# The first two expert quads of a transformer pair: TensorE's down and gate products moved ahead of the shared expert's

## The chip, the cores and the metric

The kernel runs on one core of one Trainium2 chip. The metric is the time of one execution on the device in microseconds (us), as the median of several runs. Engines are named as the profile names them: PE is TensorE, DVE is VectorE, ACT is ScalarE, POOL is GpSimd and SP is SyncE.

## The reference, cut to what matters

Two transformer blocks follow each other over 256 tokens of 1024 features. The first ends in a mixture of 32 experts beside one shared expert; the second is a recurrent block with attention and a wide MLP. Only the mixture is touched here:

```python
def hier_moe(h, ...):
    t = h.reshape(-1, d)                                   # 256 x 1024
    ...                                                    # router: weights of 2 experts per token -> combine
    a = jnp.einsum('nd,edf->nef', t, w_gate)               # 32 experts, D_FF = 256
    b = jnp.einsum('nd,edf->nef', t, w_up)
    hid = jax.nn.silu(a) * b * combine[:, :, None]
    routed = jnp.einsum('nef,efd->nd', hid, w_down)
    shared = (jax.nn.silu(t @ w_sh_gate) * (t @ w_sh_up)) @ w_sh_down
    return (routed + shared).reshape(bsz, slen, d)
```

Everything is float32. Each of an expert's three matrices is 1 MB (1024 KB), so the experts' weights are 96 slabs of 1 MB.

## The kernel before, in words

The experts are worked in eight **quads** of four. A quad has 12 slabs: four gate slabs, four up slabs, four down slabs. They stand in a ring of 12 places (with two more aside). Slab n is loaded by `expert_slabs`: SyncE issues the even ones and GpSimd the odd ones, both at line 442, and each first waits until `expert_slab_used` says that the slab 12 before it has been used. TensorE raises that count by four at the end of each group of expert products. The count reached at the end of quad 0's up product lets the up slabs of quad 1 be issued, the end of quad 0's down product the down slabs of quad 1, the end of quad 1's gate product the gate slabs of quad 2, and so on: **each group of products releases a batch of four slabs**, those of the same group in the quad after it (quad 0's gate product releases two, the last of quad 1's gate slabs).

For one quad TensorE does, by names in the code:

- `gather`: products of the tokens with a 0/1 selection matrix, which pick the tokens of the quad's experts (line 2191 in the trace). ScalarE and VectorE copy its result out of PSUM with a gain (`gathered`, `gathered_first`), and that copy is the operand of the expert products.
- `gate_or_up`: 64 records of line 2215 for the gate and 64 for the up product. Both halves lie in PSUM bank 1.
- ScalarE's `silu_of` (line 928) and then VectorE's `hidden_of` (line 1551) make the hidden values from them. `turn_hidden` (line 2222) transposes these on TensorE, VectorE's `turned_hidden` (line 1556) copies them out, and `down` (line 2229) makes the rows.
- `combine_rows` (line 2236) adds the rows, weighted, to the sums in banks 4 to 7. `turn_weights` (line 2282) transposes the combining weights.

The **shared expert** is woven in. `shared_unit(0)` and `(1)` are its gate product, before the first quad. `shared_unit(2)` and `(3)` are its up product, 24 matmuls each (lines 2169 to 2171). VectorE multiplies the two into `sact` and raises `sh_hidden` (line 1569). TensorE transposes them (line 2273), ScalarE and VectorE split them in high and low parts (`split("shared", ...)`), and the shared down product (lines 2064 to 2066, 24 matmuls here) opens the sums in banks 4 to 7.

Nothing schedules this: each engine runs its instructions in the order in which they are written, and waits on semaphores (`wait_ge`). So the order of the code around the change is what sets the order of the work. On VectorE the order ahead of `hidden_of(0)` is: `gathered_first(0)`, `gathered_first(1)` (line 1522), the routing weights (lines 1536 to 1543), `weigh` (line 1496), `select` for the next quads (line 1487). `gathered_first(1)` waits for the second `gather_first` of TensorE. Gathers of quads 2 and 3 go four at a time into bank 0, two chunks in each: `gather(1, (0, 1), 0, ...)`, `(2, 3)`, `(4, 5)`, `(6, 7)`, and each waits until the one before it has been copied out, by ScalarE and VectorE in turns.

Of the kernel before, what the change touches and what calls it, by code (L numbers as in the profile page):

```python
# [17 lines left out]
P = 128  # L18
# [5 lines left out]
TT = S // P  # L24
# [7 lines left out]
GROUPS, EPG, EXPERTS, FF = 4, 8, 32, 256  # L32
CAP = 32
QUAD = 4
QUADS = EXPERTS // QUAD
SLOTS = QUAD * CAP
# [14 lines left out]
NB = 4  # L51
# [65 lines left out]
SP_AT, _ = offsets(SPLITS)  # L117
# [5 lines left out]
def build(nc, A, out):  # L123

    ctx = ExitStack()
    with ctx:
# [7 lines left out]
        def const(name):  # L134
# [6 lines left out]
            scalar=("meta_std", "router_high", "mix_std", "group_exp", "pair_exp", "lambda_exp"),  # L141
            tensor=("angles", "kpe_swapped", "mix_sums", "routed", "ranks", "expert_totals"))

        def mark(name):

            engine = next(e for e, names in MARKS.items() if name in names)
            return ev(f"{engine}_mark"), MARKS[engine].index(name) + 1
# [12 lines left out]
        def ev(name):  # L160

            if name not in made:
                made[name] = ctx.enter_context(nc.semaphore(name))
            return made[name]
# [985 lines left out]
        def _(dve):  # L1150
            v = nc.vector
# [395 lines left out]
            def hidden_of(q):  # L1547

                dve.wait_ge(ev("expert_slab_used"), q * RING + 2 * QUAD)
                dve.wait_ge(ev("silu_done"), q + 1)  # L1550
                v.tensor_tensor(hid, gact, ps[:, 1, FF:2 * FF], ALU.mult).then_inc(ev("hidden_ready"), 1)  # L1551

            def turned_hidden(q):

                dve.wait_ge(ev("hidden_turned"), q + 1)
                v.tensor_copy(hidT, ps[:, 2, 0:FF].rearrange("p (f s) -> p f s", f=2)).then_inc(ev("hidT_ready"), 1)

            def rows_of(q):

                dve.wait_ge(ev("expert_slab_used"), (q + 1) * RING)  # L1560
                if q:
                    dve.wait_ge(ev("combined"), q)
                v.tensor_copy(yrow[:, 512:D], ps[:, 3, :]).then_inc(ev("rows_by_vector"), 1)

            hidden_of(0)
            dve.wait_ge(ev("unit_used"), u0 + 4)
            for t in range(TT):
                dve.wait_ge(ev("sh_gate"), t + 1)
                v.scalar_tensor_tensor(out=sact[:, t, :], in0=ps[:, (3, 0)[t], 0:FF], scalar=st(5, t), in1=sact[:, t, :],
                                       op0=ALU.mult, op1=ALU.mult).then_inc(ev("sh_hidden"), 1)  # L1570
            turned_hidden(0)
            rows_of(0)
            split("shared", make_hidden, ch(HL, 0, 2), S, ch(HH, 0, 2))
            gathered(5, 1, 2, 0)

# [305 lines left out]
        def _(pe):  # L1881
# [176 lines left out]
            def used_after(last):  # L2058
                last.then_inc(ev("unit_used"), 1)
# [100 lines left out]
            def shared_unit(k, c0=0, c1=4):  # L2160
                pe.wait_ge(ev("unit_split"), u0 + k + 1)
                up, j = divmod(k, 2)
                b = (u0 + k) % NB
                for c in range(4 * j + c0, 4 * j + c1):
                    w = slice((c % 4) * FF, (c % 4 + 1) * FF)
                    for t in range(TT):
                        tk = slice(t * P, (t + 1) * P)
                        o = ps[:, (1 + t, (3, 0)[t])[up], 0:FF]
                        mm(o, xh2[:, c, tk], WH[:, b, w], start=c == 0, stop=False)
                        mm(o, xl2[:, c, tk], WH[:, b, w], start=False, stop=False)  # L2170
                        last = mm(o, xh2[:, c, tk], WL[:, b, w], start=False, stop=c == DC - 1)
                if c1 == 4:
                    last.then_inc(ev("unit_used"), 1)
# [35 lines left out]
            def gate_or_up(slabs, up, x, arriving=False):  # L2209

                for c in range(DC):
                    if arriving:
                        pe.wait_ge(ev("xg_by_scalar" if c < 4 else "xg_by_vector"), c % 4 + 1)
                    for j in range(QUAD):
                        last = mm(ps[j * CAP:(j + 1) * CAP, 1, up * FF:(up + 1) * FF],  # L2215
                                  x(c)[:, j * CAP:(j + 1) * CAP], slabs[j][:, c * FF:(c + 1) * FF],
                                  start=c == 0, stop=c == DC - 1, skip_group_check=True)
                return last

            def turn_hidden():  # L2220
                for f in range(2):
                    last = tr(ps[:, 2, f * P:(f + 1) * P], hid.rearrange("p (q c) -> p c q", c=2)[:, f, :], ident[:])
                return last
# [16 lines left out]
            def wait_slabs(q, kind):  # L2240
                for j in range(QUAD):
                    pe.wait_ge(*slab_e(q * RING + kind * QUAD + j))
# [10 lines left out]
            pe.wait_ge(ev("sh_gate"), TT)  # L2253
            wait_slabs(0, 0)
            gate_or_up(quad_slabs(0, 0), 0, x, True).then_inc(ev("expert_slab_used"), QUAD)
            pe.wait_ge(*mark("overflow_known"))
            gather_first(1)
            wait_slabs(0, 1)
            gate_or_up(quad_slabs(0, 1), 1, x).then_inc(ev("expert_slab_used"), QUAD)
            shared_unit(2)  # L2260
            shared_unit(3)
            pe.wait_ge(ev("hidden_ready"), 1)
            turn_hidden().then_inc(ev("hidden_turned"), 1)
            pe.wait_ge(ev("hidT_ready"), 1)
            pe.wait_ge(ev("sh_hidden"), TT)
            wait_slabs(0, 2)
            down(quad_slabs(0, 2)).then_inc(ev("expert_slab_used"), QUAD)
            pe.wait_ge(ev("sel_ready"), 3)
            gather(1, (0, 1), 0, 2 * SLOTS).then_inc(ev("gathered"), 1)
            pe.wait_ge(ev("rows_by_scalar"), 1)  # L2270
            for f in range(2):
                for t in range(TT):
# [5 lines left out]
            def turn_weights():  # L2278
# [7 lines left out]
            turn_weights()  # L2286
            pe.wait_ge(ev("xg_by_scalar"), 10)
            gather(1, (2, 3), 0, 2 * SLOTS).then_inc(ev("gathered"), 1)
            pe.wait_ge(ev("xg_by_vector"), 8)
            wait_slabs(1, 0)  # L2290
            gate_or_up(quad_slabs(1, 0), 0, lambda c: xg_half[0][:, c, SLOTS:2 * SLOTS])\
                .then_inc(ev("expert_slab_used"), QUAD)
            pe.wait_ge(ev("split_low"), SP_AT["shared"] + 2)
            for k in range(2):
                un = u0 + 4 + k
                pe.wait_ge(ev("unit_split"), un + 1)
                for t in range(TT):
                    tk = slice(t * P, (t + 1) * P)
                    for n in range(2):
                        last = triple_rows(ps[:, 4 + 2 * t + n, :], HH[:, k, tk], HL[:, k, tk], un % NB, n, k == 0, False,  # L2300
                                           skip=True)
                used_after(last)

            for q in range(1, QUADS):
                o, half = divmod(q, 2)
                if half == 0:
                    pe.wait_ge(ev("xg_by_scalar"), 4 * (o + 2))
                    pe.wait_ge(ev("xg_by_vector"), 4 * (o + 2))
                x = lambda c: xg_half[o % 2][:, c, half * SLOTS:(half + 1) * SLOTS]
                if q > 1:  # L2310
                    wait_slabs(q, 0)
                    gate_or_up(quad_slabs(q, 0), 0, x).then_inc(ev("expert_slab_used"), QUAD)
                if q == QUADS - 1:
                    combine_rows(q - 1)
                    keep_busy(16, 0)
                if o + 1 < OCTETS:
                    pe.wait_ge(ev("sel_ready"), o + 3)
                    pe.wait_ge(ev("xg_by_vector"), 8 + 2 * q)
                    gather((o + 1) % 2, (4 * half, 4 * half + 1), 0, 2 * SLOTS).then_inc(ev("gathered"), 1)
                wait_slabs(q, 1)  # L2320
                gate_or_up(quad_slabs(q, 1), 1, x).then_inc(ev("expert_slab_used"), QUAD)
                if o + 1 < OCTETS:
                    pe.wait_ge(ev("xg_by_scalar"), 8 + 2 * q + 2)
                    gather((o + 1) % 2, (4 * half + 2, 4 * half + 3), 0, 2 * SLOTS).then_inc(ev("gathered"), 1)
                if half == 0:
                    pe.wait_ge(ev("rows_by_vector"), q)
                    pe.wait_ge(ev("sel_w_ready"), o + 1)
                    turn_weights()
                if q < QUADS - 1:
                    combine_rows(q - 1)  # L2330
                pe.wait_ge(ev("hidden_ready"), q + 1)
                turn_hidden().then_inc(ev("hidden_turned"), 1)
                pe.wait_ge(ev("hidT_ready"), q + 1)
                if half == 0:
                    pe.wait_ge(ev("sel_T_ready"), o + 1)
                wait_slabs(q, 2)
                down(quad_slabs(q, 2)).then_inc(ev("expert_slab_used"), QUAD)
# [294 lines left out]
```

## Time and profile before

| | before |
|---|---|
| median of 3 runs | 881.74 us (880.6 to 881.96) |
| the profiled execution's own time | 879.64 us |
| its span | 878.0 us |
| granted clock of TensorE, mean | 0.967 |
| PE busy | 797.6 us (91%) |
| DVE, ACT, POOL busy | 482.6 us (55%), 383.0 us (44%), 47.6 us (5%) |
| DMA | 205.81 MB, mean 234 GB/s |

The table is of one profiled execution but for its first row. Its time is 1.6 us above its span, and 2.1 us under the median of the three runs. Shares of busy time are means over stages with different limits: the profile's 40 slices show where the DMA engines are full and where TensorE's clock is granted at half of full speed, and the trace shows in which order the waits end.

### The profile page before, as it was taken

The page shows a single profiled execution, that of the slowest core. Times are in us where ns is not written, and L with a number is a line of the kernel's source. Part 1 is how long each engine was busy: PE and PEld are TensorE (multiplying, and loading weights), DVE is VectorE, ACT ScalarE, POOL GpSimd, SP SyncE. Part 2 cuts the span into 40 slices and gives each one's busy share as a digit, 9 for nine tenths or more (in the row PEclk, how much of TensorE's full clock was granted, in tenths as well). Part 3 has the DMA queues.
Part 4 walks back from the last instruction along what each step waited for, and adds up shares of the span by engine and source line. Part 5 has one row for each costly group of instructions (what it writes and reads, how often), then busy time and mean ns, then how long its engine had stood idle before and what let it go on. Part 6 is the DMA issues. An engine that isn't in the chain of part 4 may idle for free.

```text
span 878.0 us, 13431 instructions
## 1 busy us (share of the span) xinstructions
PE 797.6 (91%) x5491; PEld 633.9 (72%) x5491; DVE 482.6 (55%) x799; ACT 383.0 (44%) x650; POOL 47.6 (5%) x114
## 2 busy tenths in 40 slices
PE   6997999999568666979999999999999999999995
PEld 5986789675234423459999876678878999999974
DVE  6777658311010030084926787677676666666675
ACT  5574667211000200075457656564344544444454
POOL 5000120011000101000000000000000000000000
PEclk9999999999889888899999999999999999999998
DMA  9960185899999999996428544346555655555101
GB/s 279 375 233 33 50 334 217 330 402 419 421 421 421 420 421 422 402 326 200 140 85 300 192 156 137 103 163 232 172 176 192 191 190 184 181 183 182 43 1 48
DMA packets 77998, 205.81 MB, mean 234 GB/s; under 512 B 5720, under 2 KB 48896, under 8 KB 65648
## 3 DMA queue, kind: packets, MB, share of 16 engines
q1 hardware_dynamic: 69454, 150.44, 48.6%
q0 software_dynamic: 8480, 54.49, 15.3%
q8 instruction: 45, 0.74, 0.3%
q14 instruction: 17, 0.14, 0.0%
q10 hardware_dynamic: 2, 0.00, 0.0%
HBM read 203.87 MB, written 1.05 MB: 233 GB/s over the span
## 4 chain that ended last, share of the span: by engine, by line
PE 69%; DMA 14%; DVE 8%; ACT 6%; issue 3%; SPq 0%; POOL 0%; ACTq 0%; DVEq 0%
DMA big<-in_w_gate 13%; PE ps L2064 11%; PE ps L2065 10%; PE ps L2066 10%; PE ps L1886 8%; PE ps L1888 8%; PE ps L1887 8%; PE ps L2215 6%; PE ps L2191 2%; PE ps L2229 1%; ACT WH L669 1%; DVE WL L1166 1%; PE ps L2434 1%; PE ps L2448 1%; ACT WH L678 1%
## 5 line engine op out<-in xcount | busy, mean ns | idle before, releaser
L1174 DVE TENSOR_TENSOR WL<-big,WH 128x1024 fp32r<-128x1024 f32 x154 | 186.6, 1222 | 95.8 <-ACT WH L678 95.2
L678 ACT ACTIVATE WH<-big 128x1024 fp32r<-128x1024 f32 x154 | 160.4, 1053 | 62.6 <-PE ps L2066 62.1
L1886 PE MATMUL ps<-XH,WH 128*128 128x256 f32 (+1 forms) x640 | 185.1, 289 | 1.0 <-DVE XL L1666 0.5
L1888 PE MATMUL ps<-XH,WL 128*128 128x256 f32 (+1 forms) x640 | 182.7, 285 | 0.0
L1887 PE MATMUL ps<-XL,WH 128*128 128x256 f32 (+1 forms) x640 | 182.6, 285 | 0.0
L1886 PEld LDWEIGHTS ps<-XH,WH 128*128 128x128 f32 x640 | 123.2, 193 | 3.9 <-issue 2.0
L1887 PEld LDWEIGHTS ps<-XL,WH 128*128 128x128 f32 x640 | 123.2, 193 | 0.8
L1888 PEld LDWEIGHTS ps<-XH,WL 128*128 128x128 f32 x640 | 123.1, 192 | 0.0
L2215 PE MATMUL ps<-big 128*32 128x256 f32 x1024 | 75.1, 458 | 38.9 <-DMA big<-in_w_gate 27.4
L2064 PE MATMUL ps<-WH,XH 128*128 128x512 f32 x240 | 99.0, 412 | 1.5 <-ACT big L1001 1.2
L2215 PEld LDWEIGHTS ps<-big 128*32 128x32 f32 x1024 | 41.0, 131 | 73.8 <-issue 61.6
L2065 PE MATMUL ps<-WH,XL 128*128 128x512 f32 x240 | 93.8, 391 | 0.0
L2066 PE MATMUL ps<-WL,XH 128*128 128x512 f32 x240 | 93.7, 390 | 0.0
L1551 DVE TENSOR_TENSOR big<-big,ps 128x256 f32<-128x256 f32 x8 | 3.4, 421 | 120.3 <-ACT big L928 120.2
L2064 PE MATMUL ps<-WH,HH 128*128 128x512 f32 x152 | 59.9, 394 | 0.6 <-DVE HL L1841 0.6
L2065 PE MATMUL ps<-WH,HL 128*128 128x512 f32 x152 | 59.5, 392 | 0.0
L2066 PE MATMUL ps<-WL,HH 128*128 128x512 f32 x152 | 59.3, 390 | 0.0
L2064 PEld LDWEIGHTS ps<-WH,XH 128*128 128x128 f32 x240 | 45.0, 188 | 15.8 <-issue 5.2
L1166 DVE TENSOR_TENSOR WL<-big,WH 128x1024 fp32r<-128x1024 f32 (+1 forms) x39 | 40.5, 1045 | 24.8 <-ACT WH L669 24.6
L2066 PEld LDWEIGHTS ps<-WL,XH 128*128 128x128 f32 x240 | 45.0, 188 | 9.7
L2065 PEld LDWEIGHTS ps<-WH,XL 128*128 128x128 f32 x240 | 45.2, 188 | 7.4
L1116 ACT ACTIVATE HH<-big 128x256 fp32r<-128x256 f32 x32 | 13.4, 417 | 76.1 <-DVE big L1838 76.1
(399 smaller groups left out, 1084.8 us busy)
## 6 DMA issues: line engine op xcount, KB each, us to landing
big<-in_w_in SPq DMA_DIRECT2D x35, 1024.0 KB, 9.5
big<-in_w_gate SPq DMA_DIRECT2D x16, 1024.0 KB, 16.4
big<-in_w_up SPq DMA_DIRECT2D x16, 1024.0 KB, 17.2
big<-in_w_down SPq DMA_DIRECT2D x16, 1024.0 KB, 18.4
big<-in_w_gate POOLq DMA_DIRECT2D x16, 1024.0 KB, 18.4
big<-in_w_up POOLq DMA_DIRECT2D x16, 1024.0 KB, 19.1
big<-in_w_down POOLq DMA_DIRECT2D x16, 1024.0 KB, 19.5
big<-in_w_mlp_up SPq DMA_DIRECT2D x16, 1024.0 KB, 5.5
```

The source lines that it names most:

```text
L678: s.activation(dst, src, ACT.Copy).then_inc(ev("unit_high"), 1)
L1116: s.activation(HH[:, f % 2, :], zx[:, f % 2, :], ACT.Copy).then_inc(ev("relu_high"), 1)
L1166: v.tensor_tensor(dst, src, h.bitcast(F32), ALU.subtract).then_inc(ev("unit_split"), 1)
L1174: v.tensor_tensor(dst, src, h.bitcast(F32), ALU.subtract).then_inc(ev("unit_split"), 1)
L1886: mm(o, h, rh, start=first, stop=False, skip_group_check=skip)
L1887: mm(o, h, rl, start=False, stop=False, skip_group_check=skip)
L1888: return mm(o, l, rh, start=False, stop=last, skip_group_check=skip)
L2064: mm(o, h, WH[:, b, w], start=first, stop=False, skip_group_check=skip)
L2065: mm(o, l, WH[:, b, w], start=False, stop=False, skip_group_check=skip)
L2066: return mm(o, h, WL[:, b, w], start=False, stop=last, skip_group_check=skip)
L2191: last = mm(o, h_tok[:, t, c * P:(c + 1) * P], sel[:, b, t, first:first + width].bitcast(F32), start=t == 0, stop=t == TT - 1)
L2215: last = mm(ps[j * CAP:(j + 1) * CAP, 1, up * FF:(up + 1) * FF], x(c)[:, j * CAP:(j + 1) * CAP], slabs[j][:, c * FF:(c + 1) * FF], start=c ...
```

## The change

Five things move; no product is added or left out.

1. In quad 0, TensorE's up product comes right behind the gate product, and `gather_first(1)`, which stood between them, behind the up product.
2. `turn_hidden` and its wait for `hidden_ready` come ahead of the shared expert's up units. `shared_unit(2)` now stands between the transpose and the down product, `shared_unit(3)` behind the first gather for quad 2.
3. Quad 1's gate product comes ahead of the shared transposes, `turn_weights` and the gather `(2, 3)`.
4. The shared down product (`shared_down`) moves from ahead of quad 1's up product to behind it and its two gathers, ahead of `combine_rows(0)`.
5. The shared up products go to PSUM banks 5 and 6 (before 3 and 0), so that VectorE can take them (`sh_hidden`) after `turned_hidden(0)` and `rows_of(0)`.

```diff
@@ VectorE
             hidden_of(0)
+            turned_hidden(0)
+            rows_of(0)
             dve.wait_ge(ev("unit_used"), u0 + 4)
             for t in range(TT):
                 dve.wait_ge(ev("sh_gate"), t + 1)
-                v.scalar_tensor_tensor(out=sact[:, t, :], in0=ps[:, (3, 0)[t], 0:FF], scalar=st(5, t), in1=sact[:, t, :],
+                v.scalar_tensor_tensor(out=sact[:, t, :], in0=ps[:, 5 + t, 0:FF], scalar=st(5, t), in1=sact[:, t, :],
                                        op0=ALU.mult, op1=ALU.mult).then_inc(ev("sh_hidden"), 1)
-            turned_hidden(0)
-            rows_of(0)
             split("shared", make_hidden, ch(HL, 0, 2), S, ch(HH, 0, 2))
             gathered(5, 1, 2, 0)
@@ TensorE
             gate_or_up(quad_slabs(0, 0), 0, x, True).then_inc(ev("expert_slab_used"), QUAD)
+            wait_slabs(0, 1)
+            gate_or_up(quad_slabs(0, 1), 1, x).then_inc(ev("expert_slab_used"), QUAD)
             pe.wait_ge(*mark("overflow_known"))
             gather_first(1)
-            wait_slabs(0, 1)
-            gate_or_up(quad_slabs(0, 1), 1, x).then_inc(ev("expert_slab_used"), QUAD)
-            shared_unit(2)
-            shared_unit(3)
             pe.wait_ge(ev("hidden_ready"), 1)
             turn_hidden().then_inc(ev("hidden_turned"), 1)
+            shared_unit(2)
             pe.wait_ge(ev("hidT_ready"), 1)
-            pe.wait_ge(ev("sh_hidden"), TT)
             wait_slabs(0, 2)
             down(quad_slabs(0, 2)).then_inc(ev("expert_slab_used"), QUAD)
             pe.wait_ge(ev("sel_ready"), 3)
             gather(1, (0, 1), 0, 2 * SLOTS).then_inc(ev("gathered"), 1)
+            shared_unit(3)
+            pe.wait_ge(ev("xg_by_scalar"), 8)
+            pe.wait_ge(ev("xg_by_vector"), 8)
+            wait_slabs(1, 0)
+            gate_or_up(quad_slabs(1, 0), 0, lambda c: xg_half[0][:, c, SLOTS:2 * SLOTS])\
+                .then_inc(ev("expert_slab_used"), QUAD)
+            pe.wait_ge(ev("sh_hidden"), TT)
             pe.wait_ge(ev("rows_by_scalar"), 1)
...
             turn_weights()
             pe.wait_ge(ev("xg_by_scalar"), 10)
             gather(1, (2, 3), 0, 2 * SLOTS).then_inc(ev("gathered"), 1)
-            pe.wait_ge(ev("xg_by_vector"), 8)
-            wait_slabs(1, 0)
-            gate_or_up(quad_slabs(1, 0), 0, ...)
-            pe.wait_ge(ev("split_low"), SP_AT["shared"] + 2)
-            for k in range(2): ...                  # the shared down product, now in shared_down()
             for q in range(1, QUADS):
...
                     gather((o + 1) % 2, (4 * half + 2, 4 * half + 3), 0, 2 * SLOTS).then_inc(ev("gathered"), 1)
+                if q == 1:
+                    shared_down()
```

On TensorE, from the second half of quad 0's gate product on, before (32x256 is the form of a gate or up product, 128x128 `gather_first`, the first row of 2169 opens `shared_unit(2)`; x15 and x31 count the rest of a group):

```order
L2191 MATMUL ps<-sel,hT 128x128 [waits sel_ready,vector_mark]
L2191 MATMUL ps<-sel,hT 128x128 x15
L2215 MATMUL ps<-big 32x256 [waits slab_in_slot_4,expert_in_slot_5,expert_in_slot_3,slab_in_slot_2]
L2215 MATMUL ps<-big 32x256 x31
L2169 MATMUL ps<-WH,XH 128x256 [waits unit_split]
```

and in the same place now:

```order
L2215 MATMUL ps<-big 32x256 [waits slab_in_slot_4,expert_in_slot_5,expert_in_slot_3,slab_in_slot_2]
L2215 MATMUL ps<-big 32x256 x31
L2191 MATMUL ps<-sel,hT 128x128 [waits sel_ready,vector_mark]
L2191 MATMUL ps<-sel,hT 128x128 x15
L2222 MATMUL ps<-ident,big 128x128 [waits hidden_ready]
L2222 MATMUL ps<-ident,big 128x128
L2169 MATMUL ps<-WH,XH 128x256 [waits unit_split]
```

The up product and the gather have changed places, and the wait for `hidden_ready` stands ahead of the shared expert's matmuls instead of behind 48 of them.

On TensorE, before quad 1's gate product (32x256) before, from the transposes of the combining weights on (2282; `gather` is 128x256):

```order
L2191 MATMUL ps<-sel,hT 128x256 [waits xg_by_scalar]
L2191 MATMUL ps<-sel,hT 128x256 x3
L2215 MATMUL ps<-big 32x256 [waits slab_in_slot_0,expert_in_slot_11,expert_in_slot_1,slab_in_slot_10,xg_by_vector]
L2215 MATMUL ps<-big 32x256 x31
L2064 MATMUL ps<-WH,HH 128x512 [waits unit_split,split_low]
```

and now, from the gather `(2, 3)` on, which is behind quad 1's gate product here, to the first matmul of the shared down product (128x512):

```order
L2191 MATMUL ps<-sel,hT 128x256 [waits xg_by_scalar]
L2191 MATMUL ps<-sel,hT 128x256 x3
L2191 MATMUL ps<-sel,hT 128x256 [waits xg_by_vector,sel_ready]
L2191 MATMUL ps<-sel,hT 128x256 x3
L2215 MATMUL ps<-big 32x256 [waits slab_in_slot_4,expert_in_slot_5,expert_in_slot_3,slab_in_slot_2]
L2215 MATMUL ps<-big 32x256 x31
L2191 MATMUL ps<-sel,hT 128x256 [waits xg_by_scalar]
L2191 MATMUL ps<-sel,hT 128x256 x3
L2064 MATMUL ps<-WH,HH 128x512 [waits unit_split,split_low]
```

Two gathers into the same bank now stand next to each other, with a wait for VectorE's copy (`xg_by_vector`) between them; the shared down product is behind the up product.

On VectorE, behind the routing weights and `hidden_of(0)` (line 1551), the whole of what moves:

```order
 L1487 TENSOR_TENSOR sel<-rank_or,iota_slot 128x256 x2
 L1551 TENSOR_TENSOR big<-big,ps 128x256 [waits silu_done,expert_slab_used]
-L1569 SCALAR_TENSOR_TENSOR XT<-ps,stat,XT 128x256 [waits sh_gate,unit_used]
-L1569 SCALAR_TENSOR_TENSOR XT<-ps,stat,XT 128x256 [waits sh_gate]
 L1556 COPY big<-ps 128x256 [waits hidden_turned]
 L1563 COPY big<-ps 128x512 [waits expert_slab_used]
+L1571 SCALAR_TENSOR_TENSOR XT<-ps,stat,XT 128x256 [waits sh_gate,unit_used]
+L1571 SCALAR_TENSOR_TENSOR XT<-ps,stat,XT 128x256 [waits sh_gate]
 L1433 COPY XT<-ps 128x256 [waits sh_turned] x2
 L1189 TENSOR_TENSOR HL<-XT,HH 128x256 [waits split_high] x2
```

The work of the shared up product is taken after the copies of quad 0's transposed hidden values and rows; what stands ahead of `hidden_of(0)` is as before.

## Rows read from the trace of the kernel before

**Rows 1.** page, the span in 40 slices of 21.95 us: bandwidth of each.

```profile
GB/s 279 375 233 33 50 334 217 330 402 419 421 421 421 420 421 422 402 326 200 140 85 300 192 156 137 103 163 232 172 176 192 191 190 184 181 183 182 43 1 48
```

**Rows 2.** TensorE, 228 to 372 us: start, us, instruction [idle before <-releaser].

```profile
230.50 6.50 PE L2215 MATMUL ps<-big 128*32 128x256 f32 x64 [6.30 <-DMA big<-in_w_gate]
...
290.58 5.35 PE L2215 MATMUL ps<-big 128*32 128x256 f32 x64 [4.53 <-DMA big<-in_w_gate]
...
320.38 5.94 PE L2215 MATMUL ps<-big 128*32 128x256 f32 x64 [4.78 <-DMA big<-in_w_gate]
...
350.28 6.34 PE L2215 MATMUL ps<-big 128*32 128x256 f32 x64 [5.46 <-DMA big<-in_w_gate]
```

**Rows 3.** chain that ended last, 120 to 240 us: start, us, what.

```profile
208.73 21.63 DMA big<-in_w_gate
```

**Rows 4.** SyncE's DMA issues, 100 to 240 us: start, us, what.

```profile
164.44 0.80 SPq L442 DMA_DIRECT2D big<-in_w_up  x2
175.32 1.03 SPq L442 DMA_DIRECT2D big<-in_w_down  x2
...
194.74 0.80 SPq L442 DMA_DIRECT2D big<-in_w_up  x2
204.49 0.81 SPq L442 DMA_DIRECT2D big<-in_w_down  x2
```

**Rows 5.** stretches of 2 us: busy times, then granted clock, DMA share, GB/s.

```profile
164.00:166.00 2.00, 2.00 (x22) 1.69 (x15) 1.28 (x4) 0.38 (x1) 1.05 (x2) 1.00 0.27 45
...
176.00:178.00 2.00, 2.00 (x14) 1.64 (x12) 0.36 (x2) 0.78 (x2) 0.64 (x2) 1.00 0.83 242
```

**Rows 6.** TensorE, 135 to 235 us: the first quad and most of the second.

```profile
156.95 3.84 PE L2191 MATMUL ps<-sel,hT 128*128 128x128 f32 x32
160.72 3.66 PE L2215 MATMUL ps<-big 128*32 128x256 f32 x64
164.31 0.39 PE L2169 MATMUL ps<-WH,XH 128*128 128x256 f32 x1
...
170.15 0.41 PE L2222 MATMUL ps<-ident,big 128*128 128x128 f32 x2
171.62 3.64 PE L2229 MATMUL ps<-big 128*32 128x512 f32 x32 [1.06 <-DVE big L1556]
175.19 2.00 PE L2191 MATMUL ps<-sel,hT 128*128 128x256 f32 x8
177.02 0.60 PE L2273 MATMUL ps<-ident,XT 128*128 128x128 f32 x4
...
178.11 1.99 PE L2191 MATMUL ps<-sel,hT 128*128 128x256 f32 x8
180.04 3.66 PE L2215 MATMUL ps<-big 128*32 128x256 f32 x64
...
189.20 1.89 PE L2191 MATMUL ps<-sel,hT 128*128 128x256 f32 x8
...
196.44 3.60 PE L2236 MATMUL ps<-big 128*128 128x512 f32 x8
...
200.79 3.64 PE L2229 MATMUL ps<-big 128*32 128x512 f32 x32 [0.52 <-DVE big L1556]
```

**Rows 7.** VectorE, 144 to 200 us.

```profile
160.83 1.12 DVE L1522 TENSOR_SCALAR big<-ps,gain_pc 128x128 f32<-128x128 f32 x4 [6.16 <-PE ps L2191]
...
164.93 0.42 DVE L1551 TENSOR_TENSOR big<-big,ps 128x256 f32<-128x256 f32 x1
...
180.15 0.88 DVE L1532 TENSOR_SCALAR big<-ps,gain_pc 128x256 f32<-128x256 f32 x2 [0.82 <-PE ps L2191]
```

**Rows 8.** ScalarE, 148 to 200 us.

```profile
164.45 0.38 ACT L928 ACTIVATE big<-ps 128x256 f32<-128x256 f32 x1 [1.35 <-PE ps L2215]
```

**Rows 9.** DMA issues of 175 to 177 us: KB each, median us to landing.

```profile
big<-in_w_down SPq DMA_DIRECT2D x2, 1024.0 KB, 7.7
big<-in_w_down POOLq DMA_DIRECT2D x2, 1024.0 KB, 12.3
```

More of the change, by code:

```diff
@@ L2167, in shared_unit @@
                         tk = slice(t * P, (t + 1) * P)
-                        o = ps[:, (1 + t, (3, 0)[t])[up], 0:FF]
+                        o = ps[:, (1 + t, 5 + t)[up], 0:FF]
                         mm(o, xh2[:, c, tk], WH[:, b, w], start=c == 0, stop=False)
@@ L2288, in _, with shared_down @@
             gather(1, (2, 3), 0, 2 * SLOTS).then_inc(ev("gathered"), 1)
-            pe.wait_ge(ev("xg_by_vector"), 8)
-            wait_slabs(1, 0)
-            gate_or_up(quad_slabs(1, 0), 0, lambda c: xg_half[0][:, c, SLOTS:2 * SLOTS])\
-                .then_inc(ev("expert_slab_used"), QUAD)
-            pe.wait_ge(ev("split_low"), SP_AT["shared"] + 2)
[L2294 to L2302, printed above, removed]
+            def shared_down():
+                pe.wait_ge(ev("split_low"), SP_AT["shared"] + 2)
+                for k in range(2):
+                    un = u0 + 4 + k
+                    pe.wait_ge(ev("unit_split"), un + 1)
+                    for t in range(TT):
+                        tk = slice(t * P, (t + 1) * P)
+                        for n in range(2):
+                            last = triple_rows(ps[:, 4 + 2 * t + n, :], HH[:, k, tk], HL[:, k, tk], un % NB, n, k == 0,
+                                               False, skip=True)
+                    used_after(last)
             for q in range(1, QUADS):
```

## The prediction

> **What bounds the kernel now.** I read the 40 slices first, then the chain that ended last, then the timelines of the engines where the chain leads, around the change. In the slices [rows 1] the DMA moves 402 to 422 GB/s in slices 9 to 17, from about 176 to 373 us, against 217 and 330 in the two slices before. So from quad 0's down product on, the experts' weights are a stream at the DMA's own rate. The chain agrees: it holds a gate slab of quad 3 for 21.63 us between its issue and its landing [rows 3], and TensorE's gate products of the later quads all start on a landed slab, after 4.5 to 6.3 us idle [rows 2]. From 230.50 to 350.28 us there are four quads, 119.78 us, so 12 slabs take 29.95 us and one takes 2.50. TensorE has slack in these quads; what counts is when the stream starts and whether it runs dry.
>
> It can run dry only where a batch is released late. TensorE releases, SyncE and GpSimd issue. Quad 0's up product ends at about 164.3 and SyncE issues at 164.44; the down product ends at 171.62 + 3.64 = 175.26 and SyncE issues at 175.32 [rows 4, 6]. Ahead of each the DMA has a hole: its share is 0.27 in 164 to 166 us and 0.83 in 176 to 178 [rows 5]. Those four down slabs, four gate slabs and four up slabs (issued at 194.74) are 29.95 us of stream. Call the end of quad 0's down product D0 = 175.26 and that of quad 1's D1 = 200.79 + 3.64 = 204.43. D1 - D0 = 29.17, which is 0.78 less than 29.95: the stream just doesn't run dry before the next batch comes. The latency from release to data is the same at both ends and drops out. This is the sum that the change must be put into: **the stream moves by the delay of D0, plus whatever D1 - D0 has over 29.95.**
>
> **The first stretch, to D0.** The up product now starts at 156.95 and ends 3.59 later (164.31 - 160.72), at 160.54. That releases its batch 3.8 us earlier and fills the hole of 164 to 166. `gather_first(1)` takes 3.77 (160.72 - 156.95) and ends at 164.31, as late as the up product did. Then TensorE stands at `hidden_ready`. VectorE is in order, and ahead of `hidden_of(0)` it has `gathered_first(1)`, seven small steps of the routing weights, `weigh` and `select`. All of them start behind that gather: VectorE's copy starts at 160.83, 0.11 after the gather's end, and the hidden values are ready at 164.93 + 0.42 = 165.35 [rows 7], 4.63 after it. ScalarE's silu was ready just before, at 164.83 [rows 8]; now the up product is done sooner, so ScalarE's own work behind the gather sets it, and it is a table load and a silu behind the same copies, still ahead of VectorE. Before, the 4.63 lay under the up product and the shared matmuls. Now hidden is ready at 164.31 + 4.63 = 168.94 and TensorE starts the transposes at 168.99: **a new wait of 4.7 us**. Everything on TensorE is queued behind it.
>
> The transposes take 0.3 of TensorE's time, `shared_unit(2)` half of 5.84 (170.15 - 164.31 for two units), 2.92. The copy of the transposed values lies under that unit, so the idle 1.06 before the down product goes. Down starts at 172.2 and ends 3.64 later: D0' = 175.85, 0.6 later than before.
>
> **The second stretch, to D1.** Gather 1.83 (177.02 - 175.19), `shared_unit(3)` 2.92, gate product 3.59: 184.1. The gate batch is 0.5 later than before, hidden by the stream. Then the shared transposes and the weights' transposes 1.09 (178.11 - 177.02), gather `(2, 3)` 1.93 (180.04 - 178.11): 187.15. The sact work and the shared split on VectorE (behind the copies now) are done under the gate product and this gather. Next comes a gather into the same bank: it waits for VectorE's copy of 0.88 [rows 7] and two handovers, **1.0 us idle** that the shared down product hid before. Then gather, up, gather 7.24 (196.44 - 189.20), the shared down product 5.57 (189.20 - 180.04 - 3.59), combine, turn and its short wait 4.35 (200.79 - 196.44), down 3.64. Sum: 187.15 + 1.0 + 7.24 + 5.57 + 4.35 + 3.64 = 208.95 = D1'. The new banks of the shared up products add no wait: what the first gather left in 5 and 6 is copied out ahead of the hidden values, for which TensorE has waited by then.
>
> D1' - D0' = 33.1, 3.15 over the stream's 29.95. So the stream now runs dry before quad 1's down batch. Shift: 0.6 + 3.15 = 3.75 us. What the earlier up batch gained is spent, since the stream waits for D0' anyway.
>
> **TensorE's clock.** It is 1.00 in both stretches of [rows 5]. The trace doesn't show a wait of 4.7 us here, but it shows four like it: after 6.30, 4.53, 4.78 and 5.46 us idle, the gate product took 6.50, 5.35, 5.94 and 6.34 instead of 3.64 to 3.66 [rows 2, 6], so part of it ran at 1.2 instead of 2.4 GHz. That is 1.7 to 2.9 extra. The two nearest in length (4.53 and 4.78) give 1.7 and 2.3; I take 2.0. Bounds: nothing, if the low level falls in the idle itself, and 2.9. It falls on `shared_unit(2)` and the down product and delays D0 and D1 alike. It does not drop out: D0' becomes 177.85, D1' 210.95, and the shift 5.75. The Trainium skill (TensorE: Matmul & The Clock Gate, "What's actually happening") calls the slow clock the default, released by activity, and advises to leave the ramp out of a model as under 1% of a usual span. By that advice the shift would be 3.75. The rows of the waits decide for me: they show the price each time, and here it lies on the way to both releases.
>
> **The two queues.** SyncE's two down slabs landed 7.7 us after issue, GpSimd's 12.3 [rows 9]: at a start from empty SyncE's run ahead. Where the batch behind a hole restarts, this order is dealt anew, and a gate slab that TensorE awaits can land half a slab, 1.25 us, earlier or later. I take 0.25 earlier, as less of a lead is built up. The Trainium skill (DMA: Bandwidth & Descriptors, "Issuing engines are not separate DMA queues") has them interleave on the same 16 engines whoever issued; by that the term would be zero.
>
> **The sum.** 3.75 + 2.0 - 0.25 = 5.5 us. From 350 us on all work hangs on the last gate slabs, so the shift goes through to the end. The profiled execution's 879.64 becomes 885.1. That execution is 2.1 under the median of the runs, and against the median of 881.74 the time is **887.2 us**.
>
> **Rivals.**
> - *The clock stays up* or its drop falls inside the wait: shift 3.5, 885.2 us. For it: the wait is at the short end of those in rows 2. Against it: each of the four cost at least 1.7.
> - *A longer low clock or a second one*: the shared unit and the down product together run at half, and the 1.0 us wait comes on top of a disturbed stretch; 2.9 instead of 2.0, and as much as half a slab lost in the queues' order: 5.5 + 0.9 + 1.5 = 7.9, 889.6 us.
> - *Nothing changes*: TensorE waits 4.5 to 6.3 us in every later quad [rows 2], so its delay of 4.5 is taken from that. It is true for TensorE and not for the DMA, which has no slack to catch up with [rows 1]. 881.7 us. It would need D1' - D0' within 29.95.
> - *Faster*: the up batch, released 3.8 us earlier, fills the holes of 164 to 166 (0.73 x 2) and of 176 to 178 (0.17 x 2), 1.8 us in all, and the stream stays ahead: 879.9 us. It decides at D0' = 173.5: the hidden values must be ready 2.4 us sooner than I have them, which only VectorE's chain being shorter than 4.63 gives; and D1' must stay below 203.4. Its instructions ahead of `hidden_of(0)` are the same as before, so this is unlikely.
>
> **The numbers.** Forecast 0.65, clock stays up 0.17, longer low clock 0.09, nothing 0.05, faster 0.04. The first three are all slower by more than 0.2% (1.8 us), which is what a measurement here can tell from no change. So slower 0.91, same 0.05, faster 0.04. The range goes from the clock rival less 1.2 for the queues, 884.0, to just above the longer low clock, 889.8.
>
> **What would show it.** On TensorE: the up product right behind the gate at about 157; idle of 4.7 us before line 2222 with VectorE's line 1551 as the releaser; a granted clock of 0.5 somewhere in 167 to 175; idle of about 1 us between two gathers near 190; the down products ending near 177.9 and 211. On the DMA: no hole at 164, one of about 4 us or more before 180, and a new one of 3 us near 210, which before had none. Quad 3's gate product starts near 236 instead of 230.50, and the later ones each 5 to 6 us late. I am wrong if the wait for `hidden_ready` is short, if the DMA has no hole near 210, or if quad 3's gate product starts within 2 us of 230.5.

## The result, and the profile after

The changed kernel takes **885.79 us** (median of 5 runs, 885.18 to 886.12) against 880.60 us for the kernel before beside it (5 runs, 880.21 to 881.96). The ratio is 1.0056, with a 95% interval of 1.0043 to 1.007: slower, clear of noise, by 5.2 us. The profiled execution took 885.37 us, its span is 883.7 us and its mean granted clock 0.965, so the profiled pair is 5.7 us apart.

The page's bandwidth of each slice (22.09 us here) stands beside [rows 1]:

```profile
GB/s 279 377 215 44 49 336 214 331 372 365 421 421 421 421 421 421 411 346 217 143 34 343 181 170 99 141 121 244 184 190 182 183 183 184 185 184 187 48 1 48
```

Slices 9 and 10 (176.7 to 220.9 us) had 402 and 419 GB/s before. Now they have 372 and 365: two holes in the weight stream. The first begins at the end of slice 8 and runs into slice 9, the second lies in slice 10.

TensorE in the first two quads (start, us, then the group; in brackets the idle ahead of it and what ended that), to be laid beside [rows 6]:

```profile
153.21 7.11 PE L2215 MATMUL ps<-big 128*32 128x256 f32 x128
160.26 3.84 PE L2191 MATMUL ps<-sel,hT 128*128 128x128 f32 x32
168.55 0.70 PE L2222 MATMUL ps<-ident,big 128*128 128x128 f32 x2 [4.45 <-DVE big L1551]
168.90 0.56 PE L2169 MATMUL ps<-WH,XH 128*128 128x256 f32 x1
...
174.11 3.64 PE L2229 MATMUL ps<-big 128*32 128x512 f32 x32
...
186.98 1.89 PE L2191 MATMUL ps<-sel,hT 128*128 128x256 f32 x8
189.93 1.97 PE L2191 MATMUL ps<-sel,hT 128*128 128x256 f32 x8 [1.06 <-DVE big L1532]
...
207.06 3.64 PE L2229 MATMUL ps<-big 128*32 128x512 f32 x32 [0.52 <-DVE big L1556]
```

128 records of line 2215 in one piece are quad 0's gate and up product back to back. Then comes the gather, then 4.45 us of nothing, ended by VectorE's hidden values. The shared unit begins at 168.90 and the down product only at 174.11, so 24 matmuls took 5.21 us. The two gathers at 186.98 and 189.93 have the idle 1.06 us between them. The down products end at 174.11 + 3.64 = 177.75 and 207.06 + 3.64 = 210.70.

VectorE, beside [rows 7]:

```profile
164.13 1.13 DVE L1522 TENSOR_SCALAR big<-ps,gain_pc 128x128 f32<-128x128 f32 x4 [9.62 <-PE ps L2191]
...
168.08 0.41 DVE L1551 TENSOR_TENSOR big<-big,ps 128x256 f32<-128x256 f32 x1
```

Its copies start when the second gather ends; the hidden values follow 3.95 us after their start, ready at 168.49. ScalarE, beside [rows 8]:

```profile
166.42 0.38 ACT L928 ACTIVATE big<-ps 128x256 f32<-128x256 f32 x1
```

Its silu is ready at 166.80, so ScalarE too stands late in this wait (2.7 us after the gather's end), and VectorE comes 1.28 us after it, straight from the instruction ahead.

Stretches of the changed kernel (busy time of each engine, then granted clock, DMA share, GB/s), beside [rows 5], and under them SyncE's issues, beside [rows 4]:

```profile
160.00:164.00 4.00, 4.00 (x40) 3.65 (x32) 0.00 (x0) 1.64 (x5) 1.05 (x2) 1.00 1.02 418
164.00:168.00 4.00, 0.10 (x1) 0.00 (x0) 3.62 (x15) 2.76 (x5) 0.00 (x0) 0.87 1.00 416
168.00:172.00 4.00, 3.45 (x16) 3.45 (x17) 0.92 (x3) 0.00 (x0) 0.00 (x0) 0.50 1.02 430
172.00:176.00 4.00, 4.00 (x32) 2.65 (x34) 0.00 (x0) 0.00 (x0) 0.00 (x0) 0.77 0.35 147
176.00:180.00 4.00, 4.00 (x33) 2.38 (x22) 0.69 (x1) 0.89 (x2) 1.05 (x2) 1.00 0.28 61
...
208.00:210.00 2.00, 2.00 (x24) 0.60 (x20) 0.00 (x0) 0.00 (x0) 0.00 (x0) 1.00 0.63 262
210.00:212.00 2.00, 2.00 (x36) 1.04 (x32) 1.23 (x3) 0.60 (x1) 0.97 (x2) 1.00 0.31 53
```

```profile
160.39 0.80 SPq L442 DMA_DIRECT2D big<-in_w_up  x2
177.81 0.81 SPq L442 DMA_DIRECT2D big<-in_w_down  x2
...
210.76 0.81 SPq L442 DMA_DIRECT2D big<-in_w_down  x2
```

The stretch of 160 to 164, and the next, are full: the up batch, issued at 160.39, closes the old hole. But the DMA then has little from 172 to 180 us, until the down batch issued at 177.81 flows, and little again around 210, ahead of the batch issued at 210.76. The granted clock goes to 0.50 over 168 to 172.

The gate products of quads 3, 6 and 7, beside [rows 2]:

```profile
236.96 6.16 PE L2215 MATMUL ps<-big 128*32 128x256 f32 x64 [6.30 <-DMA big<-in_w_gate]
...
326.40 5.81 PE L2215 MATMUL ps<-big 128*32 128x256 f32 x64 [4.80 <-DMA big<-in_w_gate]
...
356.22 6.26 PE L2215 MATMUL ps<-big 128*32 128x256 f32 x64 [5.51 <-DMA big<-in_w_gate]
```

They start 6.46, 6.02 and 5.94 us later than before.

### The profile page after: what moved, and what is told of

It reads as the page before. It is cut to its first block, busy times and chain, and to the rows that moved or that the text cites. A ratio compares the mean times of both kernels' runs of the same rounds, so it can differ in the third digit from the quotient of the medians.

```text
span 883.7 us, 13432 instructions
## 1 busy us (share of the span) xinstructions
PE 797.6 (90%) x5491; PEld 635.2 (72%) x5491; DVE 482.6 (55%) x799; ACT 383.2 (43%) x650; POOL 47.9 (5%) x114
## 4 chain that ended last, share of the span: by engine, by line
PE 68%; DMA 14%; DVE 9%; ACT 5%; issue 3%; SPq 0%; POOL 0%; ACTq 0%; DVEq 0%
DMA big<-in_w_gate 13%; PE ps L2064 10%; PE ps L2066 10%; PE ps L2065 10%; PE ps L1886 8%; PE ps L1888 7%; PE ps L1887 7%; PE ps L2215 6%; PE ps L2191 2%; PE ps L2229 1%; ACT WH L678 1%; ACT WH L669 1%; DVE WL L1166 1%; PE ps L2440 1%; PE ps L2454 1%
```

## The experiments

Two numbers of each execution carry the argument. **D0** is the end of quad 0's down product, counted from the start of its first gate product, since executions differ by up to 2.7 us in when they get there (the table's second column). **D1 - D0** is the time from there to the end of quad 1's down product; 29.95 us is what the stream needs for the three batches between. All are read on TensorE as above, in the profiled execution of each kernel; for the kernel before the start is this row's:

```profile
153.36 3.66 PE L2215 MATMUL ps<-big 128*32 128x256 f32 x64
```

"By the rule" is the change of D0, plus what D1 - D0 has over 29.95.

| kernel | first gate product, us | D0 | D1 - D0 | by the rule | expected | median against before | ratio (95%) |
|---|---|---|---|---|---|---|---|
| before | 153.36 | 21.90 | 29.17 | | | | |
| changed | 153.21 | 24.54 | 32.95 | +5.6 | +5.5 | 885.79 / 880.60 | 1.0056 (1.0043 to 1.007) |
| filler in the wait | 153.81 | 22.29 | 32.97 | +3.4 | +3.2 | 883.17 / 880.17 | 1.0030 (1.0015 to 1.0045) |
| shared unit ahead | 153.60 | 21.54 | 32.96 | +2.7 | +1.0 | 881.96 / 880.25 | 1.0017 (1.0006 to 1.0029) |
| hidden first | 151.09 | 17.56 | 32.96 | -1.3 | -1.3 | 878.59 / 880.17 | 0.9988 (0.9975 to 1.0) |
| up product only | 153.34 | 21.58 | 29.16 | -0.3 | 0 | 879.90 / 880.17 | 1.0004 (0.9991 to 1.0017) |
| shared down late | 151.39 | 24.73 | 25.28 | +2.8 | +2.5 | 882.02 / 880.17 | 1.0020 (1.0004 to 1.0037) |
| both repairs | 153.28 | 17.57 | 25.28 | (below) | -3.7 | 876.85 / 880.25 | 0.9966 (0.9954 to 0.9979) |
| filler in late quads | 153.64 | 21.90 | 29.21 | 0 | 0 | 880.56 / 880.25 | 1.0001 (0.9987 to 1.0014) |

### A filler in the new wait

```diff
+            keep_busy(18, 0)
             pe.wait_ge(ev("hidden_ready"), 1)
             turn_hidden().then_inc(ev("hidden_turned"), 1)
             shared_unit(2)
```

> The changed kernel with 18 matmuls of no use (4.1 us) ahead of the wait for hidden_ready, so TensorE is busy in the new wait. Theory: the low granted clock behind that wait is a term of its own, about 2.3 us, that delays quad 0's and quad 1's down products alike. The clock stays at 1.00, the shared unit takes 2.9 instead of 5.2 us, the down products end near 175.4 and 208.4, and the time is 3.2 us over before (ratio 1.0036) instead of 5.2. Rival: the clock costs nothing because the weight stream sets the time anyway: still 5.2 over before (1.006).

TensorE in this kernel (line 2126 is the filler):

```profile
164.45 4.36 PE L2126 MATMUL ps<-router 128*128 128x512 f32 x18
169.15 0.51 PE L2222 MATMUL ps<-ident,big 128*128 128x128 f32 x2 [0.34 <-DVE big L1551]
...
172.46 3.64 PE L2229 MATMUL ps<-big 128*32 128x512 f32 x32
...
205.43 3.64 PE L2229 MATMUL ps<-big 128*32 128x512 f32 x32 [0.52 <-DVE big L1556]
```

The wait shrinks to 0.34 us because the filler lies in it; the hidden values come no sooner. But the shared unit and the end of the transposes now take 172.46 - 169.15 = 3.31 us together, against 174.11 - 168.55 = 5.56. That is 2.25 us for nothing but the clock. The median is 3.0 us over before instead of 5.2 (883.17 against 880.17). The low clock is a term of its own, and it doesn't drop out.

The medians carry this, not the whole time of the profiled execution. That was the slowest of twelve, 885.26 us, as long as the changed kernel's 885.37. Counted from the first gate product, its last quad's gate product (354.77 us) still starts 2.05 us sooner than the changed kernel's. But this execution began its first gate product 0.6 us later, and behind the last one a late down slab and one more low clock gave some 1.4 back:

```profile
373.71 5.34 PE L2229 MATMUL ps<-big 128*32 128x512 f32 x32 [1.43 <-DMA big<-in_w_down]
```

In the changed kernel this product took 3.64 us. The twelve runs lie in two groups, five within 880.5 to 881.2 and seven from 882.9 to 885.3; all but the slowest are below the lowest of the changed kernel's five (885.18). The two intervals overlap a little, 1.0045 above against 1.0043 below.

### The shared unit ahead of the wait

```diff
+            shared_unit(2)
             pe.wait_ge(ev("hidden_ready"), 1)
             turn_hidden().then_inc(ev("hidden_turned"), 1)
-            shared_unit(2)
```

> The changed kernel with the shared unit that now follows the transposes put ahead of the wait for hidden_ready, so 2.9 us of the wait are filled with the kernel's own work. Theory: TensorE waits 1.5 us, too short for a low clock, then 0.6 for the copy of the transposed values that nothing covers now; the down products end near 173.1 and 206.1, and the time is 1.0 us over before (1.001). Rival: the copy of the transposed values and the banks hand the gain back: 3 or more over before.

TensorE, and under it two stretches with the granted clock:

```profile
168.94 0.51 PE L2222 MATMUL ps<-ident,big 128*128 128x128 f32 x2 [1.59 <-DVE big L1551]
169.96 5.18 PE L2229 MATMUL ps<-big 128*32 128x512 f32 x32 [0.52 <-DVE big L1556]
```

```profile
164.00:168.00 4.00, 3.36 (x29) 3.15 (x27) 3.23 (x14) 3.15 (x5) 0.00 (x0) 1.00 1.01 422
168.00:172.00 4.00, 2.54 (x14) 0.91 (x18) 1.31 (x4) 0.00 (x0) 0.00 (x0) 0.71 1.01 426
```

The waits are as expected, 1.59 and 0.52 us. **The expectation missed on the clock**: I had called these waits too short for a low clock, and the down product took 5.18 us instead of 3.64, with a granted clock of 0.71 over 168 to 172. The median came out at 1.7 us over before, not 1.0. Neither theory had that; the rule, fed with the D0 of this execution, gives 2.7, and this execution, at 884.35 us, was the slowest of its kernel's twelve (879.82 to 884.35). The others need not have met the low clock in the same place, so how much of the 1.7 is the clock stays open.

### The hidden values first on ScalarE and VectorE

```diff
@@ ScalarE
             gathered_first(0)
+            act.wait_ge(ev("expert_slab_used"), 2 * QUAD)
+            s.activation(gact, ps[:, 1, 0:FF], ACT.Silu).then_inc(ev("silu_done"), 1)
             gathered_first(1)
...
-            silu_of(0)
@@ VectorE
             gathered_first(0)
+            ...                      # the steps of hidden_of(0)
             gathered_first(1)
+            ...                      # the steps of turned_hidden(0)
...
-            hidden_of(0)
-            turned_hidden(0)
```

> The changed kernel with ScalarE's silu and VectorE's hidden and transposed copies of quad 0 put ahead of the second gather's copies and the routing weights. Theory: the new wait is VectorE's queue order. The wait goes, the clock stays up, quad 0's down product ends near 171.0 and quad 1's near 203.9, and the time is 1.3 us under before (0.9985). Rival: the wait has another cause (the gather or ScalarE's table loads), or the second stretch alone sets the time: 3 to 5 us over before.

```profile
158.13 3.84 PE L2195 MATMUL ps<-sel,hT 128*128 128x128 f32 x32
161.81 0.40 PE L2226 MATMUL ps<-ident,big 128*128 128x128 f32 x2
...
165.01 3.64 PE L2233 MATMUL ps<-big 128*32 128x512 f32 x32
...
197.97 3.64 PE L2233 MATMUL ps<-big 128*32 128x512 f32 x32 [0.52 <-DVE big L1562]
```

The second gather starts at 158.13 and the transposes at 161.81 with no idle time ahead of them, nor ahead of the down product. The gather itself is unchanged. What has gone is the place of `silu_of(0)` behind ScalarE's copies and routing steps, and of `hidden_of(0)` behind fifteen other instructions of VectorE. So the wait was the order of these two queues. VectorE's was the one that came last in the changed kernel, but only 1.28 us behind ScalarE's silu, so moving VectorE's steps alone would have saved 1.3 of the 4.45 us; that is an estimate from the changed kernel's rows and was not run. The kernel is now 1.6 us faster than before by the medians (878.59 against 880.17), though the interval of the ratio just touches 1.

### The up product's move alone

```diff
+            wait_slabs(0, 1)
+            gate_or_up(quad_slabs(0, 1), 1, x).then_inc(ev("expert_slab_used"), QUAD)
             pe.wait_ge(*mark("overflow_known"))
             gather_first(1)
-            wait_slabs(0, 1)
-            gate_or_up(quad_slabs(0, 1), 1, x).then_inc(ev("expert_slab_used"), QUAD)
```

(on the kernel before; nothing else changed)

> The kernel before with one edit of the five: quad 0's up product ahead of the second gather, all the rest as before. Theory: the up batch is released 3.8 us earlier and the DMA's hole at 164 us is filled, but the stream then waits for the down product, whose end (175.3) doesn't move, so no change: within 0.3 us of before. Rival: filling that hole gains what the DMA idled in it, 1.5 to 1.8 us under before (0.998).

```profile
164.00:166.00 2.00, 2.00 (x19) 2.00 (x19) 1.64 (x8) 1.97 (x4) 0.00 (x0) 1.00 0.98 406
...
174.00:176.00 2.00, 2.00 (x17) 1.06 (x7) 0.69 (x1) 0.60 (x1) 0.76 (x2) 1.00 0.15 33
```

Compare with [rows 5]. The hole of 164 to 166 us has closed, 0.27 to 0.98. It has opened again at 174 to 176, at 0.15, since the down batch comes when it did. The time doesn't move: the interval, 0.9991 to 1.0017, shuts out the rival's 0.998. The hole is only carried from one side of a batch to the other. Note also that here the same VectorE chain costs nothing: both shared units lie over it.

### The shared down product behind quad 1's down product

```diff
                 if q < QUADS - 1:                 # now 1 < q
                     combine_rows(q - 1)
...
                 down(quad_slabs(q, 2)).then_inc(ev("expert_slab_used"), QUAD)
+                if q == 1:
+                    shared_down()
+                    combine_rows(0)
```

(on the changed kernel; `shared_down()` leaves its old place)

> The changed kernel with the shared down product and the combining of quad 0 moved behind quad 1's down product. Theory: the stream's second hole, near 210 us, comes from the late release of quad 1's down batch. That release comes 9 us earlier (near 201.7), the hole goes, and only the delay of quad 0's down product is left: 2.5 us over before (1.0028). Rival: the second hole is no cost of its own, the first (before 180 us) carries it all: still 5.2 over before.

```profile
172.00:176.00 4.00, 4.00 (x35) 1.19 (x34) 0.00 (x0) 0.00 (x0) 0.00 (x0) 0.94 0.02 8
...
206.00:210.00 4.00, 4.00 (x13) 2.08 (x11) 0.00 (x0) 0.00 (x0) 0.00 (x0) 1.00 1.02 424
210.00:214.00 4.00, 4.00 (x66) 1.98 (x64) 1.36 (x3) 0.60 (x1) 0.00 (x0) 1.00 1.01 420
```

The first hole stands (0.02 in 172 to 176), the second is gone (1.02 and 1.01 over 206 to 214). Quad 1's down product, on TensorE:

```profile
197.76 3.64 PE L2229 MATMUL ps<-big 128*32 128x512 f32 x32 [1.75 <-DVE big L1556]
```

D1 - D0 falls from 32.95 to 25.28. The shared down product and the combining that moved are some 9 us; the 1.75 us of idle ahead of the down product, for the copy of the transposed values (before 0.52), took a little of that back and cost nothing. The medians are 1.85 us over before, against 5.2 for the changed kernel: the second hole has its own price, and so has the first.

### Both repairs

> Both repairs at once: silu and hidden first on ScalarE and VectorE, and the shared down product and the combining of quad 0 behind quad 1's down product. Theory: the weight stream has no hole from 158 us on, since every batch is released before the one ahead has landed (down products near 171 and 195), so it runs 3.7 us ahead of before's: 3.7 us under before (0.9958), faster than both kernels. Rival: the second repair adds nothing to the first: 1.1 under before.

```profile
164.00:168.00 4.00, 4.00 (x36) 3.36 (x38) 3.55 (x15) 1.16 (x3) 0.00 (x0) 1.00 1.00 420
168.00:172.00 4.00, 4.00 (x34) 1.75 (x27) 1.26 (x3) 0.60 (x1) 0.83 (x2) 1.00 1.01 426
172.00:176.00 4.00, 4.00 (x36) 3.65 (x38) 0.33 (x1) 0.84 (x2) 0.22 (x1) 1.00 1.02 381
206.00:210.00 4.00, 4.00 (x61) 2.55 (x51) 0.70 (x3) 0.00 (x0) 0.85 (x2) 1.00 1.02 424
210.00:214.00 4.00, 4.00 (x68) 2.30 (x66) 0.00 (x0) 0.84 (x2) 0.20 (x1) 1.00 1.01 418
```

The DMA is full in every stretch; the granted clock is 1.00. Here the rule's first part no longer holds: by the earlier D0 alone it would give 4.3 us under before. D0 is so early (17.57) that the down batch is issued at 170.91 us, before the up batch has landed (issued at 160.46, on its way for 12.3 to 12.6 us), so the stream must be set by the up batch instead. In "hidden first", with the same D0, that didn't matter, since the stream ran dry at D1 and started from there. Expected 3.7 us under before, measured 3.4 (876.85 against 880.25; 0.9966, 0.9954 to 0.9979). This version beats the kernel before, and the changed one by 8 to 9 us (0.9966 against 1.0056; 3.4 under before against 5.2 over). It keeps the change's order but for the shared down product and the combining of quad 0, which go further back, and adds the earlier silu and hidden values: the change pays once the two releases that it delayed are mended.

### A filler in the late quads

```diff
+                if q in (4, 6):
+                    keep_busy(18, 0)
                 if q > 1:
                     wait_slabs(q, 0)
```

(on the kernel before)

> The kernel before with 18 matmuls of no use (some 4 us) ahead of the gate products of quads 4 and 6, where TensorE waits 6.3 and 4.8 us for weights. Theory: TensorE's time there is free, only a late release of a batch costs: within 0.5 us of before, or as much less as the gate products gain from a clock that stays up, which the later waits take back. Rival: TensorE's delays add to the end wherever they lie: 4 to 8 us over before (1.005 to 1.009).

```profile
254.68 4.38 PE L2126 MATMUL ps<-router 128*128 128x512 f32 x18
261.06 3.66 PE L2215 MATMUL ps<-big 128*32 128x256 f32 x64 [2.00 <-DMA big<-in_w_gate]
...
315.91 4.37 PE L2126 MATMUL ps<-router 128*128 128x512 f32 x18
320.78 3.66 PE L2215 MATMUL ps<-big 128*32 128x256 f32 x64 [0.50 <-DMA big<-in_w_gate]
```

TensorE spends 4.4 us twice on nothing. Its waits ahead of the gate products shrink to 2.00 and 0.50 us, the gate products run at full speed (3.66 us, against 5.94 for quad 6 in [rows 2]), and the starts stay where they were: 320.78 against 320.38. The medians are 880.56 against 880.25 us. A delay on TensorE is free there, and the clock's gain is worth nothing. What cost 5 us in quads 0 and 1 was its place ahead of a release that the stream waited for.

## Why the prediction was right, and where its sizes were off

The forecast was 887.2 us, 5.5 over the median of the three runs; measured were 885.79, and 5.2 over the median of the five. Of the 1.4 us between, 1.1 is the starting point, as the later runs of before put their median at 880.60, and 0.3 is the change.

- **The bound.** Borne out: the rule gives 5.6 for the changed kernel, and puts all the kernels but "both repairs", where it doesn't apply, in the order of their medians. As a size it runs 0.4 to 1.0 us high for the four that are slower than before. It also stops at quad 1, while the prediction let the shift go through from there to the end. From the last gate product to the fillers behind the last down product the changed kernel took as long as before (31.4 us), but the filler experiment's execution 32.8.
- **The wait for `hidden_ready`.** 4.7 forecast, 4.45 measured. The term is VectorE's chain, 4.63: the hidden values started 4.10 us after the copies before, just behind ScalarE's silu [rows 7, 8], and 3.95 after them now that the silu is done 1.28 us ahead. The whole took 4.39 (168.49 less the start of the wait, 164.10).
- **To D0.** 0.6 late without the clock, by the filler experiment 0.4. The idle time ahead of the down product went, as said.
- **Between D0 and D1.** 33.1 forecast, 32.95 measured, the 1.06 us between the gathers in it. That idle time was not tested by itself.
- **The clock.** 2.0 forecast, 2.25 measured against the filler; inside its bounds. The Trainium skill (TensorE: Matmul & The Clock Gate, "What's actually happening") puts the ramp, for modelling, at under 1% of a typical kernel's span. The figure agrees, as 2.25 us is 0.3% of 885; that it could be left out for that was the prediction's reading. The whole change is 0.6%, and without the clock the sum would have been 3.5 instead of 5.5. The measured 5.2, and the filler's 3.0, say that here it belongs in.
- **The two queues.** This step failed: the sign was wrong. I took 0.25 us off, since less of a lead would be built up. The other terms, as measured, make 5.6, so that the wrong term brought the forecast nearer to the measured 5.2 was luck. The issues of 265 to 295 us, gate slabs, before and now (KB each, median us to landing):

```profile
big<-in_w_gate SPq DMA_DIRECT2D x2, 1024.0 KB, 19.4
big<-in_w_gate POOLq DMA_DIRECT2D x2, 1024.0 KB, 21.6
```

```profile
big<-in_w_gate SPq DMA_DIRECT2D x2, 1024.0 KB, 17.3
big<-in_w_gate POOLq DMA_DIRECT2D x2, 1024.0 KB, 21.7
```

SyncE's slabs ran 2.2 us ahead of GpSimd's before, and run 4.4 ahead now. Quad 3's gate product starts 6.46 us late where the rule gives 5.6, or 5.5 as the first gate product starts 0.15 sooner here: 1.0 lost, of which half is won back by quad 7 (5.94). Over the whole span it is some 0.2 to 0.5. TensorE waits for the last of four slabs, so a larger lead of one queue should cost time. The kernels lean that way: counted from the first gate product, quad 3's starts 1.0 to 1.3 us later than the rule says in the changed kernel, "shared unit ahead" and "hidden first", 0.2 later with the filler in the wait, and 1.2 us sooner in "shared down late", where the lead is small. But the lead stays at 4.4 while half of the 1.0 is won back, so it isn't the whole of it.

The Trainium skill (DMA: Bandwidth & Descriptors, "Issuing engines are not separate DMA queues") states that DMAs run on the same 16 engines and interleave, whichever engine started them. The trace agrees as to the bytes: over 265 to 295 us the two queues moved 6.32 and 6.28 MB before, and 6.31 and 6.32 MB now. The order in which slabs land is another matter. What goes with the lead can be read off the other kernels, over the same stretch. In the four whose stream runs dry behind quad 1's down product (D1 - D0 of 33.0) it is 4.3 to 4.5 us, in the five where it doesn't 0.3 to 2.2. So the larger lead goes with the hole at the second release, the contrary of what I had assumed; what makes it was not tested.
- **The rivals.** "Nothing changes" fell with the result, and its reason was tested apart: TensorE's slack is real (filler in late quads), the DMA has none. "Faster", by the hole filled at 164 us, fell with the move of the up product alone. "The clock stays up" is the filler experiment: 3.0 against the 3.5 I gave it. "A longer low clock" gave 2.9 for the clock and 1.5 for the queues; measured were 2.25, and 1.0 at quad 3, of which little is left at the end.

## What to carry to other kernels

Where a stream of transfers is the bound, list the instants at which the compute engine releases its batches and ask of a reordering only which of them it delays, and by more than the stream has in hand (here 0.78 us between two of them); a release that comes earlier is worth nothing if the next one doesn't. Before a product is put ahead of others on one engine, read what stands in the queues of the engines that make its operand: here fifteen instructions of VectorE, and ScalarE's silu behind its own queue, that nothing had made visible while other products lay over them.

## What the runs showed of the hardware that I had not expected

TensorE's clock fell to 1.2 GHz after two waits of 1.59 and 0.52 us, with two transposes between them, where all the drops that I had priced followed waits of 4.5 us and more: the down product behind them took 5.18 instead of 3.64 us, and the granted clock was 0.50 from 170 to 173 us. It doesn't come each time: later in the same trace a down product behind waits of 1.03 and 1.60 us took 3.64. A wait of under 4.5 us that ends in the low clock was there to be read in the trace of the kernel before, in quad 5's up product (the granted clock was 1.00 ahead of the wait and 0.50 from 302 to 304 us):

```profile
300.52 5.35 PE L2215 MATMUL ps<-big 128*32 128x256 f32 x64 [2.67 <-DMA big<-in_w_up]
```

And the lead of one DMA queue over another that carries the same load was 2.2 us in one kernel and 4.4 in the other, over the same four slabs, the larger one in every kernel in which the stream had run dry at the second release.
